# A depthwise convolution of width 31, from taps on VectorE and diagonal products to banded products over 16 channels x 8 token phases

### What does this kernel compute?

```python
def conformer_conv(h, buf, w_pw1, b_pw1, w_dw, b_dw, ln_g, ln_b, w_pw2, b_pw2):
    a = h @ w_pw1 + b_pw1                                   # 1024 -> 2048
    d = a.shape[-1] // 2
    u = a[..., :d] * jax.nn.sigmoid(a[..., d:])             # GLU
    full = jnp.concatenate([buf.astype(u.dtype), u], axis=1)
    new_buf = full[:, full.shape[1] - (CONV_WIDTH - 1):]    # last 30 rows are an output
    c = lax.conv_general_dilated(                           # causal, depthwise, 31 taps
        full, w_dw[:, None, :].astype(u.dtype), window_strides=(1,), padding='VALID',
        dimension_numbers=('NWC', 'WIO', 'NWC'), feature_group_count=d) + b_dw
    c = jax.nn.silu(layer_norm(c, ln_g, ln_b))              # over all 1024 channels
    return c @ w_pw2 + b_pw2, new_buf
```

### What does the change do?

The prompt part of the convolution goes to TensorE as a whole. A GLU row is written by VectorE in phase order: token t = 8m + j goes to row j, column m. Each chunk (128 partitions x 8 phases x 128 columns, 512 KB) is stored to device memory and loaded back so that a partition holds one of 16 channels and one of 8 phases, in 8 groups of 16 channels. The 31 taps then are 5 shifts of a banded 128x128 matrix (16 blocks of 8x8), so a chunk is 8 groups x 5 shifts = 40 float32 products of 128 columns. VectorE builds the matrices from a small table (2 tensor products of 128x2560 elements for each chunk) and adds the bias; the result goes to device memory and back (512 KB each way) into the old order of channels, with the columns still in phase order. TensorE does the products of chunk c after the pointwise products of chunk c+1. VectorE takes the decode rows, and sums the chunks so that the mean takes two products for each group in place of eight. The layer norm reads phase order, and its last step writes token order. To make room, x is first read into the tile of the convolution's result (x0), and read a second time, behind the convolution, for the residual.

```diff
 (sync engine, the DMA queue of the weights)
-        load_units(0, UNITS_ATT)
+        def store_u(c):
+            sp.wait_ge(Glu.out, 3 + NTG * (c + 1))
+            sp.dma_start(u_scr[c].rearrange("g (q i) m -> (g q) i m", i=PH), us_out[c % 2]).then_inc(Glu.u_stored, 16)
+        def load_u(c):
+            wait_count(sp, Glu.taps, 2 * c - 2)
+            wait_count(sp, Glu.u_in, 16 * c)
+            sp.wait_ge(Glu.u_stored, 16 * (c + 1))
+            sp.dma_start(u_ph[:, c % 2, :, MPAD:MPAD + MP], u_scr[c].rearrange("g p m -> p g m")).then_inc(Glu.u_in, 16)
+        def store_c(c, half):
+            sp.wait_ge(Glu.biased, 2 * c + half + 1)
+            sp.dma_start(c_scr[c, HALF * half:HALF * (half + 1)].rearrange("g p m -> p g m"), c_out[half])\
+              .then_inc(Glu.c_stored, 16)
+        def load_c(c):
+            wait_count(sp, Glu.c_in, 16 * c)
+            sp.wait_ge(Glu.c_stored, 32 * (c + 1))
+            sp.dma_start(cvp[:, c, :, 0:MP], c_scr[c].rearrange("g (q j) m -> (g q) j m", j=PH)).then_inc(Glu.c_in, 16)
...
+        for c in range(KC):
+            load_unit(2 * c + 4)
+            load_unit(2 * c + 5)
+            store_u(c)
+            if c:
+                store_c(c - 1, 0)
+            load_u(c)
+            if c:
+                store_c(c - 1, 1)
+                load_c(c - 1)
+                if c + 1 < KC:
+                    load_band(c + 1)
+        store_c(KC - 1, 0)
+        store_c(KC - 1, 1)
+        load_c(KC - 1)
+        for tg in range(NTG):
+            sp.dma_start(x[:, :, tgs(tg)], x_t[:, tgs(tg)].rearrange("(c p) t -> p c t", p=P)).then_inc(x_in[tg], 16)
+        load_units(UNITS_CONV + 4, UNITS_ATT)
...
 (GpSimd: the decode rows go, the weights of the second layer no longer wait for the taps)
-        split_units(0, UNITS_CONV)
...
-        decode_conv(0, slice(0, DEC_SPLIT))
-        decode_conv(1, slice(DEC_SPLIT, KC))
...
+        split_units(0, U_FFN0)
...
 (ScalarE: no diagonals, no first term of the sum)
-            for k in range(taps):
-                mm = act.activation(diag(k), ident[:], ACT.Copy, scale=pcol("w_dw", c * W + (W - taps + k)))
...
 (VectorE)
-            for k in range(W - pe_taps(c)):
...
-                    v.scalar_tensor_tensor(out=out, in0=ubs[u][:, h * QT + k:h * QT + k + QT], scalar=tap, in1=out,
-                                           op0=ALU.mult, op1=ALU.add).then_inc(Glu.conv, 1)
+        make_bands(0, 0)
+        make_bands(0, 1)
+        for c in range(KC):
+            glu_rows(c)
+            if c:
+                add_bias(c - 1, 0)
+                make_bands(c, 0)
+                add_bias(c - 1, 1)
+                make_bands(c, 1)
+            decode_conv(c)
+            if c >= 3:
+                add_sum(c - 2)
+        add_bias(KC - 1, 0)
+        add_bias(KC - 1, 1)
+        add_sum(KC - 2)
...
 (TensorE)
-            for h in range(2):
-                for k in range(taps):
-                    at = h * QT + W - taps + k
-                    mm = pe.matmul(DN[h][:], diag(k), ubs[u][:, at:at + QT], start=(k == 0), stop=(k == taps - 1))
-            mm.then_inc(Glu.taps, 1)
+        def conv(c):
+            pe.wait_ge(Glu.u_in, 16 * (c + 1))
+            for half in range(2):
+                pe.wait_ge(Glu.band, 2 * c + half + 1)
+                wait_count(pe, Glu.biased, 2 * (c - 1) + half + 1)
+                for g in range(HALF):
+                    for n in range(SHIFTS):
+                        mm = pe.matmul(DN[half][:, g * MP:(g + 1) * MP],
+                                       bands[:, half, g * SHIFTS + n].rearrange("p q j -> p (q j)"),
+                                       u_ph[:, c % 2, half * HALF + g, MPAD - n:MPAD - n + MP],
+                                       start=(n == 0), stop=(n == SHIFTS - 1))
+                mm.then_inc(Glu.taps, 1)
+
+        for c in range(KC):
+            gate_and_value(c)
+            if c:
+                conv(c - 1)
+        conv(KC - 1)
...
-        for c in range(KC):
-            pe.wait_ge(Glu.conv, conv_ops_before(c + 1) + 2 * CONV_OPS)
...
+        pe.wait_ge(Glu.sum, KC - 2)
+        for tg in range(NTG):
+            pe.matmul(A[tg][:, 0:TG], mean_w[:], c_sum[:, :, mgs(tg)], start=True, stop=False)
+        pe.wait_ge(Glu.c_in, 16 * KC)
+        pe.wait_ge(Glu.dec, 6 * KC)
+        for tg in range(NTG):
+            pe.matmul(A[tg][:, 0:TG], mean_w[:], cvp[:, KC - 1, :, mgs(tg)], start=False, stop=True)\
+              .then_inc(Glu.mean, 1)
```

More of the change, by code:

```diff
@@ L42 @@
 PAD = W - 1
[L43 to L56, removed]
+PH, SHIFTS = 8, 5
+MT, MP, MG = T // PH, SEQ // PH, TG // PH
+CG = P // PH
+HALF = 4
+MPAD = SHIFTS - 1
+BANDS = 2 * HALF * SHIFTS * PH
 SLOT = PAD + NQ
@@ L166, with build @@
 PASSED = [None]
-def build(nc, x_t, params, wstream, conv_state, cache_kt, cache_v, page_table, bias_row, bias_dec,
-          y_t, u_tail, us_tail, k_t, v_nat, k_scr, q_scr):
+def build(nc, x_t, params, wstream, w_bands, conv_state, cache_kt, cache_v, page_table, bias_row, bias_dec,
+          y_t, u_tail, us_tail, k_t, v_nat, k_scr, q_scr, u_scr, c_scr):
     ctx = ExitStack()
@@ L179, in build @@
     PASSED[0] = sem("waits_passed")
+    with ExitStack() as r:
+        bands = sb("bands", [P, 2, HALF * SHIFTS, CG, PH], F32, r)
+        u_ph = sb("u_ph", [P, 2, 2 * HALF, MPAD + MP], F32, r)
+        w_band = sb("w_band", [P, 2, BANDS + 2 * HALF], F32, r)
+        c_odd = sb("c_odd", [P, HALF, MP], F32, r)
+        own = sb("own", [P, CG], F32, r)
     x = sb("x", [P, KC, T])
@@ L204, in build @@
         us = sb("us", [P, KC, NB, SLOT], F32, r)
-        ub = sb("ub", [P, PAD + SEQ], F32, r)
+        u_even = sb("u_even", [P, PH, MP], F32, r)
     with ExitStack() as r:
@@ L255, in rest @@
         return tile[:, base + first:base + first + n]
[L258 to L263, removed]
+    x0 = cv
+    cvp = cv[:].rearrange("p c (j m) -> p c j m", j=PH)
+    us_out = [u_even[:], rstd[:, 0:SEQ].rearrange("p (j m) -> p j m", j=PH)]
+    c_out = [q_dec[:].rearrange("p c b q -> p (c b q)").rearrange("p (g m) -> p g m", g=HALF), c_odd[:]]
+    c_sum = ssq[:].rearrange("p (j m) -> p j m", j=PH)
+    prods = xg[:].rearrange("p a t -> p (a t)")[:, 0:NS * W].rearrange("p (b q k) -> p b q k", b=NB, q=NQ)
+    dec_sum = lnv[:, 0:NS]
     banks = [ctx.enter_context(nc.psum_tensor(f"bank{i}", [P, 512], F32)) for i in range(8)]
@@ L282, in tgs, with mgs, by_phase, from_tokens @@
         return slice(tg * TG, (tg + 1) * TG)
+    def mgs(tg):
+        return slice(tg * MG, (tg + 1) * MG)
+    def by_phase(tile):
+        return tile.rearrange("p (j m) -> p j m", j=PH)
+    def from_tokens(tile):
+        return tile.rearrange("p (m j) -> p j m", j=PH)
     w_in = [sem(f"w_in{i}") for i in range(RAW)]
@@ L319, in build @@
         out = sem("glu_out")
-        diag = sem("conv_diag")
+        w_in = sem("band_in")
+        own = sem("band_own")
+        band = sem("conv_band")
         taps = sem("conv_taps")
-        init = sem("conv_init")
-        conv = sem("conv_step")
+        biased = sem("conv_biased")
+        u_stored = sem("u_stored")
+        u_in = sem("u_in")
+        c_stored = sem("c_stored")
+        c_in = sem("c_in")
+        sum = sem("conv_sum")
         saved = [sem("conv_saved0"), sem("conv_saved1")]
@@ L429, in load_units, with load_band @@
                       .then_inc(w_in[(first + s) % RAW], 16)
-        load_units(0, UNITS_ATT)
+        def load_band(c):
+            wait_count(sp, Glu.w_in, 16 * c)
+            wait_count(sp, Glu.biased, 2 * c - 2)
+            sp.dma_start(w_band[:, c % 2], w_bands[c]).then_inc(Glu.w_in, 16)
+        def store_u(c):
[14 more added lines that the diff above has]
+            sp.dma_start(cvp[:, c, :, 0:MP], c_scr[c].rearrange("g (q j) m -> (g q) j m", j=PH)).then_inc(Glu.c_in, 16)
+        for u in range(4):
+            load_unit(u)
+            if u % 2:
+                load_band(u // 2)
+        for c in range(KC):
[16 more added lines that the diff above has]
+        load_units(UNITS_CONV + 4, UNITS_ATT)
         for n in range(2):
@@ L515, in _ @@
                            pattern=[[-1, P]], channel_multiplier=1).then_inc(consts, 1)
-        pool.memset(ub[:, 0:PAD], 0.0).then_inc(consts, 1)
+        pool.memset(u_ph[:, :, :, 0:MPAD], 0.0).then_inc(consts, 1)
+        pool.memset(own[:], 1.0).then_inc(Glu.own, 1)
+        pool.wait_ge(Glu.own, 1)
+        pool.affine_select(out=own[:], in_=own[:], compare_op=ALU.is_ge, fill=0.0, base=0, pattern=[[-PH, CG]],
+                           channel_multiplier=1).then_inc(Glu.own, 1)
+        pool.wait_ge(Glu.own, 2)
+        pool.affine_select(out=own[:], in_=own[:], compare_op=ALU.is_ge, fill=0.0, base=PH - 1, pattern=[[PH, CG]],
+                           channel_multiplier=-1).then_inc(Glu.own, 1)
         def split_unit(u):
@@ L537, in split_units @@
                         .then_inc(w_split, 1)
-        split_units(0, UNITS_CONV)
[L542 to L565, removed]
```

(169 more changed lines are left out.)

12 lines of the change are left out of this document (3 added, 9 removed).

### What did one profiled run look like?

The page is one execution under the profiler, slowest core; times in us unless marked ns, Lnnn a source line. Parts: engine busy times, 40 slices in busy tenths (PEclk is TensorE's granted clock), DMA queues, the critical chain, the costliest instruction groups (busy, mean ns, idle before and its releaser), DMA issues.

```text
span 2928.5 us, 42756 instructions
## 1 busy us (share of the span) xinstructions
PE 2764.1 (94%) x16800; PEld 2629.1 (90%) x16800; DVE 1287.0 (44%) x2082; ACT 646.0 (22%) x1247; POOL 1062.5 (36%) x758
## 2 busy tenths in 40 slices
PE   4999879999999999999999899999899999999997
PEld 3777549899999999998989899999899999999997
DVE  6599984522222222255124588831432222222226
ACT  4111134300000000023112688811120000000002
POOL 2257962132322223323222466623232223322220
PEclk9999889999999999999999999997799999999999
DMA  3000011011111111113524534342211111111111
GB/s 128 22 22 30 8 44 37 23 64 44 44 51 44 44 44 44 49 46 117 157 68 137 138 108 117 80 163 100 80 51 44 44 44 44 50 49 47 44 44 60
DMA packets 81565, 188.27 MB, mean 64 GB/s; under 512 B 25939, under 2 KB 40659, under 8 KB 81140
## 3 DMA queue, kind: packets, MB, share of 16 engines
q1 hardware_dynamic: 58132, 149.19, 16.0%
q10 hardware_dynamic: 23264, 36.61, 4.1%
HBM read 154.79 MB, written 30.99 MB: 63 GB/s over the span
## 4 chain that ended last, share of the span: by engine, by line
PE 82%; DVE 9%; issue 5%; ACT 2%; ACTq 1%; DVEq 0%; POOL 0%; POOLq 0%
PE bank L1258 52%; PE bank L1374 16%; PE bank L1475 4%; DVE cv L1006 3%; PE bank L1459 2%; DVE xg L951 2%; PE bank L1305 1%; PE bank L1543 1%; DVE xl L955 1%; PE bank L1446 1%; PE bank L1447 1%; PE bank L1505 1%; DVE ssq L941 1%; PE bank L1327 0%; DVE x L1232 0%
## 5 line engine op out<-in xcount | busy, mean ns | idle before, releaser
L1258 PE MATMUL bank<-xh,wh 128*128 128x352 f32 x3456 | 1142.8, 331 | 46.8 <-DVE xl L955 17.5
L1258 PE MATMUL bank<-xh,wl 128*128 128x352 f32 x3456 | 1124.6, 325 | 0.0
L1258 PE MATMUL bank<-xl,wh 128*128 128x352 f32 x3456 | 1124.6, 325 | 0.0
L534 POOL CAST wh<-w_raw 128x1024 fp32r<-128x1024 f32 x180 | 272.5, 1514 | 1518.7 <-PE bank L1258 1304.8
L1258 PEld LDWEIGHTS bank<-xh,wh 128*128 128x128 f32 x3456 | 661.6, 191 | 64.9 <-issue 36.6
L1258 PEld LDWEIGHTS bank<-xl,wh 128*128 128x128 f32 x3456 | 663.9, 192 | 2.2 <-issue 1.9
L1258 PEld LDWEIGHTS bank<-xh,wl 128*128 128x128 f32 x3456 | 662.3, 192 | 0.0
L536 POOL TENSOR_TENSOR wl<-w_raw,wh 128x1024 fp32r<-128x1024 f32 x180 | 435.9, 2422 | 14.4
L1072 DVE TENSOR_TENSOR bank<-bank,sg 128x352 f32<-128x352 f32 x132 | 70.3, 533 | 793.6 <-ACT sg L757 793.6
L1374 PE MATMUL bank<-hh,wh 128*128 128x352 f32 x1056 | 344.0, 326 | 16.4 <-DVE x L1083 13.8
L1374 PE MATMUL bank<-hl,wh 128*128 128x352 f32 x1056 | 339.4, 321 | 0.0
(11 more groups left out here) (154 smaller groups left out, 2540.3 us busy)
## 6 DMA issues: line engine op xcount, KB each, us to landing
w_raw<-wstream SPq DMA_DIRECT2D x196, 512.0 KB, 3.4
k_sb<-k_split SPq DMA_DIRECT2D x16, 512.0 KB, 3.5
kp<-cache_kt SPq DMA_DIRECT2D x16, 512.0 KB, 4.0
vp<-cache_v SPq DMA_DIRECT2D x16, 512.0 KB, 4.8
x<-x_t ACTq DMA_DIRECT2D x3, 1408.0 KB, 11.8
k_t<-stage ACTq DMA_DIRECT2D x8, 528.0 KB, 2.8
y_t<-x ACTq DMA_DIRECT2D x24, 176.0 KB, 2.0
k_split<-stage_h ACTq DMA_DIRECT2D x16, 256.0 KB, 4.6
```

Of the source, the lines that this page charges most:

```text
L534: pool.tensor_copy(wh[:, slot], w_raw[:, r]).then_inc(w_hi, 1)
L1258: mm = pe.matmul(out, a[:, slot, w], b[:, k, tgs(tg)], start=(k == 0 and i == 0), stop=(k == KC - 1 and i == 2))
```

### What were the times without the change?

| what | before |
|---|---|
| time, median of 3 runs | 2923.34 us |
| span of the profiled execution | 2928.5 us |
| TensorE busy | 2764.1 us (94%) |
| VectorE busy | 1287.0 us (44%) |
| ScalarE busy | 646.0 us (22%) |
| GpSimd busy | 1062.5 us (36%) |
| moved by DMA | 188.27 MB, mean 64 GB/s |
| chain that ended last | TensorE 82%, VectorE 9%, issue 5%, ScalarE 2% |

### What happened to the run time?

Change in run time: -2.8%.

| what | before | after |
|---|---|---|
| time, median of 4 runs each | 2924.24 us | 2843.61 us (2842.33 to 2844.61) |
| ratio, 95% interval | | 0.9724 (0.971 to 0.9738) |
| span of the profiled execution | 2928.5 us | 2842.0 us |
| convolution stage, last normalised rows to the mean | 60.2 to 408.9 us | 60.1 to 319.2 us |

The stage is counted from 60.2 us as in the prediction, which calls that the first normalised rows; in the trace they are the last, and the first products run from 37.5 us on. The two spans differ by 86.5 us, more than the two medians. A span was 1.7 us shorter than the time of the same execution (2842.0 of 2843.73 us), so the profiled execution of before lay some 6 us above its median, that of after at its median.

The account below looks back on a forecast made before the run. TensorE and VectorE were taken to share the convolution stage's limit; the new stage was 184 + 79 + 2 + 14 + 6 = 285 us in place of 349, about 64 us less, giving 2858 us, range 2838 to 2888.

Parts of the forecast that it names:

- Eight pointwise chunks of 22.95 us behind 60.2 us: Convolution stage: TensorE's pointwise products stay as before, 8 x 22.95 = 184 us, counted from 60.2 us.
- Banded products at the price of the attention's products of the same shape: Convolution stage: TensorE's 40 banded products a chunk cost 0.247 us each, 9.9 us a chunk, 79 us for all eight.
- VectorE no longer a limit: Convolution stage: two band tables a chunk cost about 7.4 us, everything else perhaps 8 us, in a period over 32 us.
- The way through device memory hidden but for the last chunk: Convolution stage: store and load hidden except in the last chunk, 2 us open before its products, about 14 us behind.
- 6 us for other waits: Convolution stage: an allowance of 6 us for waits in the sum of the new stage.
- The second read of x out of the way, and a few microseconds lost on strided writes: Behind the convolution: x's second read, up to 35 us, hidden under norm and pointwise products; layer norm may lose microseconds.

### Why was the prediction right?

Forecast were 2858 us (range 2838 to 2888) and a faster kernel; measured were 2843.61 us. The mechanism held, and the gain was sized 14 us too small. The new stage alone was forecast 26 us too long, at 285 us where it took 259; the miss of the whole kernel is smaller because the layer norm behind the stage took 4.5 us longer, which the sum left out, and because the stage's times come from single profiled executions, of which that of before was some 6 us slower than its median. That the time lies well inside the range owes something to that luck.

The main cause: before, two things held the stage up to the layer norm's mean, and the change takes both away. VectorE's taps made TensorE wait; with nearly all of these taps left out of the old kernel, and nothing else changed, the mean was ready 34.8 us sooner and the kernel took 2893.84 us, 33 us less than before. Some 23 us of the 34.8 were waiting, the rest products that ran at a higher granted clock (0.99 against 0.94 on the mean of the stage). What remained was TensorE's own work, and there the change saves more: its convolution products fell from 118 us (in that run with few taps) to 8.93 us for each of eight chunks, 74 us with the slow last one. When the changed kernel was given 42.9 us of banded products back (64 products a chunk in place of 40), it took 36 us longer, so this saving lies on the path. Between these two runs, which do about the same amount of convolution products, remain 12 us of kernel time and 18 us of the stage, for the new order of TensorE's work. The three parts add up to the whole: 34.8, 18.4 and 36.5 us make 89.7 us of the stage, and 33, 12 and 36 us make the kernel's 81. The stage ended at 319.2 us instead of 408.9; the layer norm and the second pointwise layer behind it gave 4.5 us back (from the mean to the first unbroken run of feed-forward products, 135.7 us before and 140.2 us after, at 459.41 us).

The steps:

- Eight pointwise chunks of 22.95 us behind 60.2 us, 184 us. This is the term that was mis-sized most, by 18 of the 26 us that the stage was forecast too long. Chunk 0's products run while VectorE normalises the rows: 105 of their 144 matmuls are recorded between 40 and 60 us, in the kernel before as in the one after. Behind 60.2 us stand 5.1 us of chunk 0 and seven chunks, 166 us. The start of the products was taken to be the moment at which the last normalised rows were there; TensorE's records of that stretch show that it began at 37.5 us. The term stands on both sides of the change; it entered the sum because the new stage was built up from its parts and the old one read as a whole.
- Banded products at the price of the attention's products of the same shape, 0.247 us each, 79 us in all: measured 0.223 us in an unbroken row, 74 us in all. The reading across from another stage held within a tenth.
- VectorE no longer a limit: held. The two band tables of a chunk took 2 x 3.1 us (forecast 7.4 us), and TensorE went on without a gap from chunk 1 to chunk 6.
- The way through device memory hidden but for the last chunk, 2 us open ahead of its products and 14 us behind them: measured 5.2 us of waiting and 11.2 us behind (308.0 to 319.2). The last load of regrouped rows took 8.33 us rather than about 5, and the products after the wait were slower too, 11.85 us in place of 8.93; with this load taken off the path the layer norm began 9.4 us sooner.
- 6 us for other waits: 2.6 us, once, for the rows of chunk 0, while VectorE was still building the first band tables. Together these terms make the stage 259 us where 285 were forecast.
- The second read of x out of the way, and a few microseconds lost on strided writes: held, 4.5 us and no wait for x. How much of the 4.5 us is the strided writes was not separated.

The decode rows' move to VectorE, part of the change, brought nothing that shows: with most taps gone, leaving nearly all of the decode rows' work out as well changed 2893.84 us to 2891.92 us, within the intervals. With the taps in place this was not run; there a tap took 0.97 us beside the decode rows and 0.66 us without them, so they may have had a share in what the taps cost.

Open: what in the new order of TensorE's work makes up the 18 us of the stage at like amounts of convolution products. By the traces TensorE was idle 8.4 us less and busy 10.2 us less. The waits of 16.1 us for the gated (GLU) rows ahead of the diagonals and the longer mean of the old order are the candidates, and no run separated them.

### What carries over to other kernels?

When a stage has two engines near its limit, forecast the new limit as the sum of what the other engine must do, not as the old time less its waits: with nearly all taps left out the stage of the old kernel shrank by 35 us, although its trace had 28.3 us of waits ahead of the diagonals and 26 us between the last diagonal product (379 us) and the last tap (405 us), because 16.1 us of waits for the GLU rows stayed and 9 us more of mean products came out behind. Build the old stage up from the same terms as the new one before subtracting: a term that is sized wrong on both sides then cancels. The detour through device memory, 512 KB each way, cost nothing here behind 23 us of other products, but the last chunk belongs in the sum by itself: there it left 5.2 us of waiting and 2.9 us of slower products ahead of the result, and a store and a load behind it.

### What did the runs show of the hardware?

VectorE's taps held up GpSimd. The cast of a weight tile, 60 to 300 us, in the kernel before (groups of instructions; count, busy us, mean ns):

```profile
L534 POOL CAST wh<-w_raw 128x1024 fp32r<-128x1024 f32 x12 | 95.5, 7960 | 133.7 <-PE bank L1258 133.7
```

and in that kernel with one VectorE tap a chunk:

```profile
L534 POOL CAST wh<-w_raw 128x1024 fp32r<-128x1024 f32 x12 | 12.5, 1041 | 191.1 <-PE bank L1258 191.1
```

7.96 us against 1.04 us for the same instruction on the mean. The mean mixes two kinds. One run of taps in the kernel before, a cast that began inside it, and the next cast, behind the run (start us, us):

```profile
147.13 31.89 DVE L1006 SCALAR_TENSOR_TENSOR cv<-ssq,par,cv 128x512 f32 x48
...
162.84 17.08 POOL L534 CAST wh<-w_raw 128x1024 fp32r<-128x1024 f32 x1 [15.76 <-PE bank L1258]
...
182.35 1.04 POOL L534 CAST wh<-w_raw 128x1024 fp32r<-128x1024 f32 x1
```

The first cast ended 0.9 us after the last tap, and so did three others, of 19.97, 21.61 and 22.79 us; the casts that began in VectorE's pauses took 1.03 to 1.04 us. GpSimd's small decode instructions were not held like that: beside the taps they took 0.89 to 0.93 us on the mean for 192 elements a partition, and 0.55 to 0.61 us with few taps. The taps read two tiles of on-chip memory each and ran back to back. The Trainium skill, "SBUF — State Buffer", section "Who interferes with whom", says that a VectorE instruction with two such inputs contends with a GpSimd instruction that reads there; the casts agree. The casts' delay did not matter here, as TensorE did not wait for the weights in this stage.

Writing or reading every eighth element cost time. The last step of the layer norm, 300 to 420 us in the changed kernel:

```profile
L756 ACT ACTIVATE xh<-xg 128x352 fp32r<-128x352 f32 x24 | 21.2, 882 | 0.8
```

```profile
L1081 DVE TENSOR_TENSOR xl<-xg,xh 128x352 fp32r<-128x352 f32 x24 | 22.8, 952 | 10.4 <-ACT xh L756 10.0
```

and the same two operations without a stride, in the kernel before:

```profile
L735 ACT ACTIVATE xh<-xg 128x352 fp32r<-128x352 f32 x23 | 11.5, 498 | 0.7
```

```profile
L1036 DVE TENSOR_TENSOR xl<-xg,xh 128x352 fp32r<-128x352 f32 x23 | 14.2, 618 | 8.6 <-ACT xh L735 7.5
```

They took 882 and 952 ns in place of 498 and 618, while the multiply by 1/std, whose rows stay contiguous in runs of 44, took 554 ns in both. The Trainium skill, "SBUF — State Buffer", section "Door 1: The DMA port swizzle", states lines of 16 bytes and a penalty for each access that crosses to a new one; the step here is 32 bytes, and the trace agrees.

A wait of TensorE cost more than its length. In the changed kernel it was idle from 291 to 296 us, and in the next 6 us its granted clock was 0.52 of full speed, near the lower of its two levels (1.2 of 2.4 GHz), and 1.00 after that; the 40 products took 2.9 us longer. In the run whose last rows were not waited for, between 281 and 299 us, the granted clock stayed at 1.00.
